# Two unread products of TensorE behind each pair of v rows in the last expert call

**Profiler page.** One profiled execution on the slowest core, in us unless ns is written; L12 is line 12 of the kernel. 1 busy time (PEld: TensorE's weight loads), 2 busy tenths in 40 slices (PEclk: granted clock), 3 DMA queues, 4 the chain that ended last, 5 costly groups with the idle time before them and its releaser, 6 DMA issues.

```text
span 3756.6 us, 31258 instructions
## 1 busy us (share of the span) xinstructions
PE 3044.5 (81%) x11602; PEld 1344.0 (36%) x11602; DVE 1963.5 (52%) x4441; ACT 366.7 (10%) x935; POOL 1535.9 (41%) x1587
## 2 busy tenths in 40 slices
PE   7999888779998888688788897888565566679999
PEld 4484446234532326223223223546111111125444
DVE  0051457777766635656666625355666666513223
ACT  1000321120000001000000001221000000002212
POOL 0010004656655653556666551003566666630000
PEclk9999998889999989889989998998888878889999
DMA  6274239989999997899999997427999999973242
GB/s 272 102 290 167 88 130 348 345 306 388 414 408 403 391 404 282 341 397 403 411 408 413 406 391 286 176 102 275 372 363 364 370 357 351 358 296 115 110 152 83
DMA packets 261506, 1130.78 MB, mean 301 GB/s; under 512 B 29797, under 2 KB 37189, under 8 KB 242281
## 3 DMA queue, kind: packets, MB, share of 16 engines
q0 software_dynamic: 221184, 805.40, 55.3%
q1 hardware_dynamic: 35496, 315.97, 21.6%
q10 hardware_dynamic: 4672, 7.41, 0.5%
HBM read 1120.20 MB, written 8.46 MB: 300 GB/s over the span
## 4 chain that ended last, share of the span: by engine, by line
PE 41%; DVE 22%; DMA 16%; POOL 7%; issue 6%; another core or an unknown queue 6%; ACT 2%; SPq 0%; DVEq 0%; ACTq 0%; POOLq 0%
DVE big L2571 9%; PE ps L1064 8%; DMA big<-in_u,xT 8%; PE ps L2378 7%; POOL big L2615 6%; PE ps L242 6%; DMA big<-in_v,xT 5%; PE ps L2293 3%; PE ps L724 1%; PE ps L1616 1%; DMA bc<-in_w_mod 1%; PE ps L1723 1%; PE ps L1183 1%; PE ps L400 1%
## 5 line engine op out<-in xcount | busy, mean ns | idle before, releaser
L2378 PE MATMUL ps<-big,bc 128*32 128x512 f32 x3072 | 1033.4, 689 | 358.8 <-DMA big<-in_v,xT 225.7
L2571 DVE CUSTOM_DVE_ANT_0 big<-big,ps 128x1024 f32<-128x1024 f32 x768 | 919.5, 1214 | 268.3 <-DMA big<-in_u,xT 198.0
L2615 POOL DMA_INDIRECT big<-in_u,xT x768 | 731.7, 953 | 629.1 <-issue 198.5
L2615 POOL DMA_INDIRECT big<-in_v,xT x768 | 730.0, 951 | 394.8 <-issue 199.9
L2378 PEld LDWEIGHTS ps<-big,bc 128*32 128x32 f32 x3072 | 189.8, 118 | 1078.4 <-issue 586.1
L1064 PE MATMUL ps<-w,xT 128*128 128x512 f32 x768 | 339.9, 600 | 5.1 <-DMA w<-in_w_in 2.3
L242 PE MATMUL ps<-w,xT 128*128 128x512 f32 x512 | 223.8, 597 | 2.8 <-ACT xT L521 1.2
L1064 PEld LDWEIGHTS ps<-w,xT 128*128 128x128 f32 x768 | 145.6, 192 | 183.3 <-issue 175.5
L2293 PE MATMUL ps<-tmp,w 128*128 128x256 f32 (+1 forms) x832 | 180.2, 377 | 24.3 <-issue 22.0
L2293 PEld LDWEIGHTS ps<-tmp,w 128*128 128x128 f32 x832 | 153.7, 206 | 48.6 <-issue 27.8
L592 POOL TENSOR_TENSOR small<-small 128x32 f32<-128x32 f32 (+1 forms) x8 | 33.2, 4154 | 299.3 <-DVE small L563 239.0
(11 more groups left out here) (371 smaller groups left out, 3227.6 us busy)
## 6 DMA issues: line engine op xcount, KB each, us to landing
w<-in_w_in SPq DMA_DIRECT2D x58, 2048.0 KB
bc<-in_w_mod SPq DMA_DIRECT2D x20, 2048.0 KB, 10.6
w<-in_w_conv SPq DMA_DIRECT2D x24, 1536.0 KB
w<-in_peer_wq SPq DMA_DIRECT2D x12, 2048.0 KB
w<-in_w_out SPq DMA_DIRECT2D x10, 2048.0 KB
w<-in_conv_out_w SPq DMA_DIRECT2D x6, 2048.0 KB
big<-in_u,xT POOLq DMA_INDIRECT x768
big<-in_v,xT POOLq DMA_INDIRECT x768
```

The lines of the kernel that those rows point to most:

```text
L2378: ins = pe.e.matmul(self.ps[32 * g:32 * g + 32, 2 + half, :], p["diag"][part % 2][:, 256 * g + 32 * m:256 * g + 32 * m + 32], p["ring"][:, ...
L2571: dve.inc(dve.e.tensor_tensor_reduce(out=row, in0=row, in1=p["xc"], scale=1.0, scalar=0.0, op0=ALU.mult, op1=ALU.add, accum_out=p["hid"][t ...
L2615: ins = pool.e.indirect_dma_start(p["ring"][:, slot, :], None, table, bass.IndirectOffsetOnAxis(index, 0))
```

**Old kernel.**

| | us |
|---|---|
| median of 3 runs (3722.81 to 3737.96) | 3734.39 |
| the profiled execution's own time | 3757.86 |
| its span | 3756.6 |
| TensorE matmuls busy | 3044.5 (81%) |
| VectorE busy | 1963.5 (52%) |
| GpSimd busy | 1535.9 (41%) |
| ScalarE busy | 366.7 (10%) |
| mean granted TensorE clock, share of full speed | 0.914 |

**Reference program.**

```python
def peer_ffn(x, w_q, sub_keys, u_emb, v_emb):       # per chunk of 128 tokens
    q = (xc @ w_q).reshape(PEER_CHUNK, PEER_HEADS, 2, PEER_HALF)
    s = jnp.einsum('thid,hikd->thik', q, sub_keys)
    ...                                              # top 16 of each half, top 16 of their sums
    u = u_emb[eidx]                                  # 8 x 16 rows of 1024 for each token
    hid = jax.nn.gelu(jnp.einsum('td,thkd->thk', xc, u))
    wgt = gate * hid
    return jnp.einsum('thk,thkd->td', wgt, v_emb[eidx])
```

**Patch.** Behind each pair of v rows of the last call, except the last eight pairs of the 128, TensorE makes two further products. Each multiplies the 128 x 128 identity by 512 columns of the keys, which lie in SBUF for the call, into PSUM bank 6. Nothing reads what they write. They are issued after the signal that frees the pair's slots. The wait ahead of them is for ScalarE's copy of the call's last query.

```diff
     def token_bank(self, half):
         return (0, 1, 5, 6)[half]
+
+    def unread_pe(self, pe):
+
+        pe.e.matmul(self.ps[:, 6, :], self.ident[:, :], self.peer_views()["keys"][:, 0:BANK], start=True, stop=True)
 
     def peer_pe(self, pe, l, stream):
...
                 pe.inc(ins, name, "sum", e // 2)
+                if l and e < 2 * P - PART // 2:
+                    pe.wait_ge(self.act, name, "q out", len(items) - 1)
+                    for _ in range(2):
+                        self.unread_pe(pe)
```

**Effect.** About level: a run takes 0.39% more time than it did.

| | us |
|---|---|
| before, median of 20 runs (3722.81 to 3740.76) | 3734.05 |
| after, median of 20 runs (3738.76 to 3760.59) | 3749.14 |
| ratio, with its 95% interval | 1.0039 (1.0029 to 1.0048) |
| loss, ratio x 3734 | 14.6 (10.8 to 17.9) |

The kernel is slower by 0.39%. The range held the time, but the forecast direction, 5 us faster, is wrong. The profiled execution of before took 3757.86 us, 24 us above its median, and that of after 3750.51 us, near its own, so the spans of the two traces can't be subtracted; stages and waits can be compared with care.

What follows compares the result with a forecast made beforehand. The prediction took the last call to be bound by its gathers. Its terms, 10 us gained, 10 lost in the last part and 5 taken back by the clock, made about 5 us faster: 3729 us, range 3705 to 3757.

Steps and rivals of the forecast that it cites:

- Bound by its gathers: Last call, 2660 to 3230 us: DMA engines 0.95 busy at 364 GB/s, TensorE busy for only 340 of 570 us.
- Two products add about 1.8 us: TensorE, per pair of v rows: 1.8 us more at the full clock, so 4.1 of the 5.8 us between pairs.
- The granted clock rises to 0.95 or more: TensorE in the last call: its gaps shrink, so the granted clock rises from 0.83 to 0.95 or more.
- A pair frees its slots some 1 us earlier: v slots, last call: earlier releases cut GpSimd's 49 us of waits; a third of at most 29 us, 10 us gained.
- 10 us behind in the last part: Last part, pairs every 2.9 us: first eight pairs need 4.1 us, 10 us lost; faster clock takes back about 5.
- The way to the other side: Start of last part: eight pairs on the backlog after TensorE's 15.79 us pause add 29 us, 3763 us; slower by over 0.5%: 0.22.

**Why the prediction was wrong: it priced TensorE's time and not its instructions.**

The main cause, by the runs, is the number of instructions that the change adds to TensorE, whatever they compute. In place of its two full products (128 weight columns, 512 columns), two narrow ones (32 and 32) at the same 120 pairs, with the same number of instructions and next to no work, made the kernel 0.24% slower (0.10 to 0.38), where the change lost 0.39% (0.29 to 0.48); four narrow products lost 0.60%, eight 1.16%. With two narrow products the granted clock between 2660 and 3230 us was 0.83, as before; with four and eight it was 0.77 and 0.76, so a share of their loss may be slower sums. The second cause is the last part, the 32 v rows that come when the u rows are done: with the products of its first eight pairs alone the kernel lost 0.16% (0.00 to 0.32). By the medians the first is the larger; the intervals overlap. Four full products at the first 112 pairs lost 0.62%, but TensorE was full there, and whether they lost by their number or by their time was not separated.

How instructions cost is shown in part. A DMA queue brings TensorE's instructions in packets of 16 KB: between 2640 and 3360 us 9 of them before, 13 after, 24 with eight narrow products. In the last of these kernels TensorE has stretches, one of 12 us, in which it starts a small matmul record every 1.4 or 2.1 us, while it runs 16 of the same in 1.04 us right behind; the DMA engines are then 1.02 busy with gathers. VectorE waits 14.81 us meanwhile for a signal of TensorE whose work was started ahead of the stretch, and GpSimd waits 40.3 us in all for experts where it waited 22.3 us before. With two and four narrow products that wait is 23.3 and 23.9 us, so the way from the slow stretches to the loss is seen with eight alone. In the changed kernel the slow stretches are fewer and shorter, four of 5 to 7 us; the trace of before has none over 3 us.

By loss over added packets, a packet goes with 7.6/4, 22.9/8 and 41.2/15 us (medians, with two, four and eight narrow products): 1.9 to 2.9 us. That TensorE waits in the slow stretches for a packet held up behind the gathers is not shown, and the times do not favour it: in the stretch of 12 us the next packet starts 1.9 us after its end, and of the four in the changed kernel one (3265.9 to 3271.5 us) has no packet within 29 us. What slows TensorE there stays open.

The Trainium skill, page "Runtime: NRT & Kernel Launch", section "Instruction fetch mechanics", says that instructions are refilled in 16 KiB blocks by a DMA queue which the engine's sequencer drives, and that the cost of crossing a block is "mostly hidden". The packets' size agrees (0.15 MB in 9). Whether the cost is hidden beside these gathers no run shows: the losses grow with the packets, but also with the instructions in them.

Step by step:

- Bound by its gathers, at 0.95 of the DMA engines: this held. The rate between 2660 and 3230 us was 364 GB/s before and 363 after.
- Two products add about 1.8 us, a pair then needs 4.1 us: near, 3.75 us from pair to pair where rows are in hand. But eight pairs without products took 7.10 us there, 0.89 us each, so the products made such a pair some 2.9 us longer, not 1.8.
- The granted clock rises to 0.95 or more: it rose from 0.83 to 0.92 there, short of that.
- A pair frees its slots some 1 us earlier, and a third of the 5% that the DMA engines have left is 10 us gained: this is the step that failed. No gain is seen: GpSimd's waits for releases were 49.2 us before and 60.5 us after (40.9 and 44.1 without the last part), and the DMA share was 0.95 and 0.96. Between 2640 and 3360 us TensorE waited 148.6 us for v rows before, so the rows, not the sums, set the pace, and a higher clock had little to give. Also, 37.0 of the 49.2 us ended at a signal of TensorE that came late, 1.5 to 3.9 us behind the end of the last sum in the ten longest of these waits, and faster sums need not shorten that.
- 10 us behind in the last part, about 5 us taken back by the clock: a loss of 5 net, near what came. From the last u gather to the last sum it took 56.9 us before and 61.4 after, 4.5 us more, and 6 us (0 to 12) when timed alone. The place is the one named. In these executions, with a pause of TensorE ahead of the part, GpSimd issued its last 16 gathers over 27.5 us instead of 18.7, waiting 1.56 us at each second one. In executions without the pause it issued them over 21.2 us without products and 22.4 us with them, and the sums ended 4.5 us later as well.
- The instructions had no term at all: the second failure. With 0 for the gain instead of 10, and some 9 us for two narrow products by their ratio, the sum is 9 + 5 = 14 us slower, against 14.6 measured. That it comes so close is partly luck, as the 9 us may be 4 to 14.
- The way to the other side, a backlog worked off at the low clock for 29 us, did not come: after the pause only the first pair ran slow (3.52 us), and over the last part's sums the clock was 0.95 (0.91 before). The kernel did get slower, but by other means.

**What to carry to other kernels.**

Filler work for TensorE costs instructions as well as time. Beside gathers that fill the DMA engines, count the added instructions and price them by a run with the same number of tiny ones; that control separates the two costs where leaving parts of the change out does not. Ask also whether the engine whose clock is to be kept up is what the stage waits for: here the rows set the pace, and at a clock raised from 0.83 to 0.92 the gathers' rate was the same. Where a stage ends in a run of releases that feed the last transfers, leave the filler out of it.

**What the runs showed of the hardware that was not expected.**

TensorE can run at one instruction every 0.7 us for many microseconds (a product and its weight load in 1.4 us, at 2892.34 to 2895.14 with eight narrow products), with nothing to wait for in the profile.

A signal of TensorE can come long after the end that the profile gives (by a model) for the work before it, in the kernel before too. VectorE then pauses. Both traces have such a pause between the turn of the last part's weights (on TensorE) and the diagonal (VectorE's write of the block-diagonal weights), in which neither engine works; before, and then after, in VectorE's timeline:

```profile
3309.50 0.29 DVE L2508 TENSOR_TENSOR bc<-ps,small 128x128 f32<-128x128 f32 x1 [15.80 <-issue]
```

```profile
3297.98 0.29 DVE L2516 TENSOR_TENSOR bc<-ps,small 128x128 f32<-128x128 f32 x1 [14.04 <-remote]
```

In the trace of after, the signal of TensorE that VectorE waits for comes at 3297.96 us, 13 us behind the last record of the turn, which ran from 3284.51 to 3284.74; the trace of before has no record of it there. One packet of the other instruction queue, q14, is seen at the start of both (at 3292 and 3284 us), but it does not make the pause: with products before the last part only, it came at 3280.83 us, and the diagonal followed the turn with 1.59 us of idle time. That execution, and the one with products in the last part only, had no such pause, so it comes and goes and explains no difference of the kernels. Why the signal comes late was not tried.
